# Second feed-forward loop of a decoder layer: sums kept in PSUM, down products a phase later, low parts of the down weights on VectorE

### Which function is being tuned?

```python
D_MODEL = 1024
D_FF = ((8 * D_MODEL // 3 + 127) // 128) * 128      # 2816

def _swiglu(x, w_gate, w_up, w_down):
    return (jax.nn.silu(x @ w_gate) * (x @ w_up)) @ w_down
...
    x = _layer_norm(DN_ALPHA * x + 0.5 * _swiglu(x, f2g, f2u, f2d), ln_g[2], ln_b[2])
```

### Which lines change?

The sums of gate and up are reduced into free columns of their PSUM banks instead of SBUF, and h is written over the gate sums in PSUM. The down products of the decode rows of phase f - 2 are issued among the gate products of phase f (before: those of f - 1 among the up products), and the count that frees a slot and a half of h is raised by these products. VectorE makes the low parts of the gate and down weights of f + 2 together at the end of phase f, in all phases; GpSimd keeps those of the up weights.

```diff
@@ -2145,7 +2145,9 @@
         m = Layout(nc, at["x2"])
         self.x = m.put("f2_x", [P, 2, KT, OWN], F32R)
         self.silu = [m.put(f"f2_silu{n}", [P, OWN]) for n in range(2)]
-        self.h = [m.put(f"f2_h{n}", [P, OWN]) for n in range(2)]
+        sums = slice(2 * OWN, 3 * OWN)
+        self.gate_sum, self.up_sum = ([core.banks[2 * n + j][:, sums] for n in range(2)] for j in (GATE, UP))
+        self.h = self.gate_sum
 
         self.h_split = [m.put(f"f2_h_split{n}", [P, 2 * OWN], F32R) for n in range(2)]
         assert m.at <= at["x2_end"]
@@ -2218,7 +2220,7 @@
 
     def on_pool(self, f, j):
 
-        return j == UP or (j == DOWN and f % 2 == 1)
+        return j == UP
 
     def wait_low(self, pe, f, j):
         on = self.on_pool(f, j)
@@ -2261,8 +2263,8 @@
                 mm = pe.matmul(high, self.low[s][:, j, k, :], self.x[:, 0, k, :], start=False, stop=True, skip_group_check=True)
                 if k == KT - 1:
                     mm.then_inc(self.gate_up, 1)
-                if f and j == UP and k % 2:
-                    self.down_decode(pe, f - 1, k // 2)
+                if f >= 2 and j == GATE and k % 2:
+                    self.down_decode(pe, f - 2, k // 2)
 
     def weights_down(self, f):
         s = f % SLOTS
@@ -2281,7 +2283,7 @@
         mm = pe.matmul(self.core.banks[6 + half][0:2 * DEC, :], self.h_split[f % 2][:, P:OWN + DEC],
                        self.weights_down(f)[part][:, 512 * half:512 * half + 512], start=f == 0 and part == 0,
                        stop=f == FT - 1 and part == 1)
-        if f == FT - 1 and n == 3:
+        if n == 3:
             mm.then_inc(self.downed, 1)
 
     def down_own(self, pe, f):
@@ -2296,7 +2298,8 @@
             pe.matmul(out, split[:, 0:P], w_hi[:, c], start=first, stop=False)
             pe.matmul(out, split[:, OWN + DEC:2 * OWN], w_hi[:, c], start=False, stop=False)
             mm = pe.matmul(out, split[:, 0:P], w_lo[:, c], start=False, stop=last)
-        mm.then_inc(self.downed, 1)
+        if last:
+            mm.then_inc(self.downed, 1)
 
     def fold_sums(self, pe):
 
@@ -2315,8 +2318,9 @@
             self.multiply(pe, f)
             if f >= 1:
                 self.down_own(pe, f - 1)
-        for n in range(4):
-            self.down_decode(pe, FT - 1, n)
+        for f in (FT - 2, FT - 1):
+            for n in range(4):
+                self.down_decode(pe, f, n)
         self.down_own(pe, FT - 1)
         self.fold_sums(pe)
 
@@ -2332,13 +2336,13 @@
         self.round(act, 1)
         for f in range(FT):
             act.wait_ge(self.summed, 2 * f + 1)
-            act.activation(self.silu[f % 2][:, :], self.silu[f % 2][:, :], ACT.Silu).then_inc(self.silu_done, 1)
+            act.activation(self.silu[f % 2][:, :], self.gate_sum[f % 2], ACT.Silu).then_inc(self.silu_done, 1)
             if f + self.AHEAD < FT:
                 self.round(act, f + self.AHEAD, (GATE, UP))
             act.wait_ge(self.h_done, f + 1)
             if f >= 2:
                 act.wait_ge(self.downed, f - 1)
-            act.activation(self.h_split[f % 2][:, 0:OWN], self.h[f % 2][:, :], ACT.Copy).then_inc(self.h_hi, 1)
+            act.activation(self.h_split[f % 2][:, 0:OWN], self.h[f % 2], ACT.Copy).then_inc(self.h_hi, 1)
             if f + self.AHEAD < FT:
                 self.round(act, f + self.AHEAD, (DOWN,))
         act.wait_ge(self.downed, FT)
@@ -2392,21 +2396,19 @@
         self.low_part(dve, 0, DOWN)
         self.lows(dve, 1, False)
         for f in range(FT):
-            for j, to in ((GATE, self.silu[f % 2]), (UP, self.h[f % 2])):
+            for j, to in ((GATE, self.gate_sum[f % 2]), (UP, self.up_sum[f % 2])):
                 _, both = self.parts(f, j)
                 dve.wait_ge(self.gate_up, 2 * f + j + 1)
-                dve.tensor_reduce(to[:, :], both.rearrange("p i n -> p n i"), AX.X, ALU.add).then_inc(self.summed, 1)
+                dve.tensor_reduce(to, both.rearrange("p i n -> p n i"), AX.X, ALU.add).then_inc(self.summed, 1)
             dve.wait_ge(self.silu_done, f + 1)
             dve.wait_ge(self.summed, 2 * f + 2)
-            dve.tensor_tensor(self.h[f % 2][:, :], self.silu[f % 2][:, :], self.h[f % 2][:, :], ALU.mult).then_inc(self.h_done, 1)
-            if f + self.AHEAD < FT:
-                self.low_part(dve, f + self.AHEAD, GATE)
+            dve.tensor_tensor(self.h[f % 2], self.silu[f % 2][:, :], self.up_sum[f % 2], ALU.mult).then_inc(self.h_done, 1)
             dve.wait_ge(self.h_hi, f + 1)
             split = self.h_split[f % 2]
             for x, to in ((slice(P, OWN), slice(OWN, OWN + DEC)), (slice(0, P), slice(OWN + DEC, 2 * OWN))):
                 dve.tensor_tensor(split[:, to], self.h[f % 2][:, x], split[:, x].bitcast(F32), ALU.subtract).then_inc(self.h_lo, 1)
-            if f + self.AHEAD < FT and not self.on_pool(f + self.AHEAD, DOWN):
-                self.low_part(dve, f + self.AHEAD, DOWN)
+            if f + self.AHEAD < FT:
+                self.lows(dve, f + self.AHEAD, False)
         dve.wait_ge(self.rows_loaded[1], 16)
         own, dec = self.norm3
         dve.wait_ge(self.downed, FT + 1)
```

### Where does the old version spend its time?

The page is one execution under the profiler, slowest core; times in us unless marked ns, Lnnn a source line. Parts: engine busy times, 40 slices in busy tenths (PEclk is TensorE's granted clock), DMA queues, the critical chain, the costliest instruction groups (busy, mean ns, idle before and its releaser), DMA issues.

```text
span 1078.6 us, 14530 instructions; the slowest of 8 cores (1068.3 to 1078.6 us)
## 1 busy us (share of the span) xinstructions
PE 990.4 (92%) x4950; PEld 818.4 (76%) x4950; DVE 657.0 (61%) x828; ACT 378.5 (35%) x485; POOL 505.6 (47%) x217
## 2 busy tenths in 40 slices
PE   4889999999999999976999999899879997899995
PEld 3668888888888888855778888688867766788884
DVE  2974655555465465453889987764462428777775
ACT  3613232332323323232362421433423304555542
POOL 2638658557665765623476543001340112455551
PEclk9999999999999999989999999999989998899998
DMA  7234653654545465699966733005722125866630
GB/s 217 80 85 151 185 181 108 200 166 142 190 143 170 156 182 182 167 244 276 264 227 194 197 118 117 1 26 169 234 78 63 52 98 195 281 229 232 230 117 23
DMA packets 52782, 171.73 MB, mean 159 GB/s; under 512 B 4303, under 2 KB 10071, under 8 KB 46823
## 3 DMA queue, kind: packets, MB, share of 16 engines
q1 hardware_dynamic: 52711, 170.80, 50.8%
HBM read 136.91 MB, written 33.88 MB: 158 GB/s over the span
## 4 chain that ended last, share of the span: by engine, by line
PE 74%; DVE 9%; DMA 6%; issue 6%; SPq 4%; ACT 1%; DVEq 0%; ACTq 0%
PE bank L709 12%; PE bank L711 12%; PE bank L710 12%; PE bank L800 4%; PE bank L802 4%; PE bank L801 4%; SPq L455 3%; DMA f_T_raw<-d_sums_rows 3%; PE bank L1317 3%; PE bank L1318 3%; PE bank L1319 3%; PE bank L2260 2%; DVE f_h_split L2407 2%; PE bank L2281 2%; DVE f_w_low L2216 2%
## 5 line engine op out<-in xcount | busy, mean ns | idle before, releaser
L617 POOL TENSOR_TENSOR f_w_low<-f_w_raw,f_w_hi 128x1024 fp32r<-128x1024 f32 x43 | 109.2, 2541 | 155.3 <-DVE f_s_raw L835 148.0
L2216 POOL TENSOR_TENSOR f_w_low<-f_w_raw,f_w_hi 128x1024 fp32r<-128x1024 f32 x33 | 82.0, 2497 | 103.6 <-ACT f_w_hi L2211 103.6
L623 POOL TENSOR_TENSOR f_s_low<-f_s_raw,f_s_hi 128x1024 fp32r<-128x1024 f32 x42 | 114.4, 2725 | 0.0
L2260 PE MATMUL bank<-f_x,f_w_hi 128*128 128x288 f32 x352 | 95.9, 343 | 2.7 <-DVE f_w_low L2216 1.9
L681 POOL TENSOR_TENSOR f_T_low<-f_T_raw,f_hi_T 128x1024 fp32r<-128x1024 f32 x20 | 53.6, 2689 | 75.4 <-ACT f_hi_T L518 75.4
L2261 PE MATMUL bank<-f_x,f_w_low 128*128 128x144 f32 x352 | 83.4, 237 | 0.0
L2261 PEld LDWEIGHTS bank<-f_x,f_w_low 128*128 128x128 f32 x352 | 70.9, 201 | 3.7
L2260 PEld LDWEIGHTS bank<-f_x,f_w_hi 128*128 128x128 f32 x352 | 70.0, 199 | 4.1 <-issue 3.2
L709 PE MATMUL bank<-x_split,f_w_hi 128*128 128x512 f32 x168 | 66.4, 395 | 2.7 <-ACT f_part L518 1.8
L709 PE MATMUL bank<-f_extra_hi,f_s_hi 128*128 128x512 f32 x168 | 66.6, 397 | 2.1 <-DVE f_extra_low L244 1.0
L2211 ACT ACTIVATE f_w_hi<-f_w_raw 128x1024 fp32r<-128x1024 f32 x66 | 66.7, 1045 | 0.0
(11 more groups left out here) (342 smaller groups left out, 2689.7 us busy)
## 6 DMA issues: line engine op xcount, KB each, us to landing
f_w_raw<-ffn_in SPq DMA_DIRECT2D x22, 1536.0 KB, 6.6
f_w_raw<-ffn_in SPq DMA_DIRECT2D x43, 512.0 KB, 6.0
h_rows<-f_h_full SPq DMA_DIRECT2D x22, 512.0 KB, 5.4
f_d_sums<-ffn_in SPq DMA_DIRECT2D x10, 1024.0 KB, 9.6
h_sums_rows<-f_h_sums SPq DMA_DIRECT2D x10, 1024.0 KB, 9.5
d_sums_rows<-f_d_sums SPq DMA_DIRECT2D x10, 1024.0 KB, 4.1
f_S_raw<-h_sums_rows SPq DMA_DIRECT2D x20, 512.0 KB, 5.9
f_T_raw<-d_sums_rows SPq DMA_DIRECT2D x20, 512.0 KB, 8.0
```

The costliest lines, as they stand in the source:

```text
L617: pool.tensor_tensor(flat(b_.w_lo[s][j]), flat(raw), flat(b_.w_hi[s][j]).bitcast(F32), SUB)\
L623: pool.tensor_tensor(b_.s_lo[s][:, x, :, :], b_.s_raw[s][:, x, :, :], b_.s_hi[s][:, x, :, :].bitcast(F32), SUB)\
L2216: eng.tensor_tensor(self.low[s][:, j, :, :], self.raw[s][:, j, :, :], self.high[s][:, j, :, :].bitcast(F32), ALU.subtract)\
L2260: pe.matmul(both, self.high[s][:, j, k, :], self.x[:, :, k, :], start=k == 0, stop=True, skip_group_check=k > 0)
```

### What were the times without the change?

| | |
|---|---|
| time, median of 3 runs | 1077.31 us (1076.08 to 1080.23) |
| span of the profiled execution, slowest core | 1078.6 us |
| span of the 8 cores | 1068.3 to 1078.6 us |
| TensorE busy over the span | 990.4 us, 92% |
| VectorE, GpSimd, ScalarE busy over the span | 657.0, 505.6, 378.5 us |
| TensorE and VectorE busy from 1000 to 1050 us | 45.46 and 38.14 of 50 us |

### What was predicted before the run?

VectorE's chain was to replace TensorE as the bound in 20 phases: about 20 x (7.5 - 6.86) = 13 us more, less 4.5 to 5 us at the loop's end, net 8 us slower: 1085 us, between 1074 and 1091.

### Faster or slower?

New time over old: 1.0053, so slower.

The changed kernel takes 1083.18 us (median); before it was 1077.31 us. The ratio is 1.0053, 95% interval 1.0037 to 1.0069: 4 to 7.4 us slower.

The account below looks back on a forecast made before the run.

Parts of the forecast that it names:

- The step on the hold: Second feed-forward loop: VectorE's SBUF-only weight subtractions wait for GpSimd's end; product and split of h, one PSUM operand, assumed not held.
- The terms of the sum: Phase after the change: 2.90 us to GpSimd's start, 2.39 its subtraction, 2 x 1.14 VectorE's weight subtractions: 7.57 us, perhaps 7.45.
- a fixed part of the held instruction: In VectorE's weight subtractions behind GpSimd: a part perhaps hidden by the hold, making the phase 7.45 us instead of 7.57.
- Twenty phases: The phases where VectorE's chain replaces TensorE as the bound: about 20 x (7.5 - 6.86) = 13 us more.
- The shorter end of the loop: Last two phases, without weights to prepare, TensorE entering ahead: 4.5 to 5 us saved of 13.1 us to the final sum.
- The net of 8 us: Whole kernel: 13 us more in 20 phases, less 4.5 to 5 us at the loop's end, giving 1085 us.
- The step that was off: Loop before the change: TensorE sets the 6.86 us phase, less one wait of about 0.77 us; alone it needs 6.1 us.

### Why was the prediction right, and where a step was off?

The forecast was slower, 1085 us, between 1074 and 1091; measured were 1083.18 us against 1077.31, slower by 0.5%. The prediction gave a chance of 0.24 to a time within 0.5% and 0.62 to a slower one; the interval of the ratio, 1.0037 to 1.0069, lies across that border, so the total alone decides little and the steps are judged one by one.

**Main cause.** The hidden width is walked in 22 phases, each from one gate reduction to the next. After the change each phase waits for VectorE's in-order chain: gate reduction, silu and two roundings on ScalarE, GpSimd's subtraction (which starts at 996.54 us, the second rounding having ended at 996.40), and then both of VectorE's weight subtractions, the first held until GpSimd's ends, before VectorE may begin the next gate reduction. That is 7.42 us a phase against 6.86 before, with 1.85 us of it spent behind GpSimd. With GpSimd taken out of the loop and its work given to VectorE the phase fell to 6.71 us, though VectorE then does more; with the gate weights' subtraction moved back ahead of the split of h, nothing else changed, it fell to 6.38 us and the loop from 158.6 to 137.1 us.

**The step on the hold was right.** Instructions with both operands in SBUF were forecast to be held, and it was assumed that those with one in PSUM are not. The weight subtractions, both operands in SBUF, are held: two take 4.20 us beside GpSimd and 2.35 us without it. The split of h, with one operand in PSUM, takes 0.37 us beside GpSimd's subtraction (996.68 us), and 2.56 us with both in SBUF (kernel before, 982.82 us). The multiplication takes 0.31 us in the changed kernel, but on the core read it never meets GpSimd's subtraction there. With the odd phases' down low parts given back to GpSimd it does, and takes 0.31 us as well; in the kernel before with only the late down products it was held, 1.47 us, with both operands in SBUF. The Trainium skill, "SBUF — State Buffer", section "Who interferes with whom", states that a VectorE instruction with two SBUF inputs contends with a GpSimd instruction that reads SBUF, and that one with at most one SBUF input, outside the 2-port performance modes, does not. These rows agree with it: 0.37 and 0.31 us with one SBUF input, 2.56, 1.47 and 4.20 us with two.

**The terms of the sum.** A phase was reckoned at 7.5 us, between 7.57 and 7.45, and 7.42 us was measured. GpSimd's start (2.87 us after the gate reduction) and its length (2.41) came as forecast; the two subtractions took 2.14 us from GpSimd's end (998.95) to the next reduction instead of 2 x 1.14. The prediction put such a difference down to a fixed part of the held instruction that the hold hides; no run shows what it is. Twenty phases were to cost 13 us more and cost 11.4. The shorter end of the loop was put at 4.5 to 5 us and gave 4.4. The net of 8 us was 7.0 on the profiled cores and 5.9 in the medians (4 to 7.4 by the interval).

**The step that was off: what bounded the loop before.** The prediction said that TensorE set the pace, less one wait a phase, so that without this wait it would run at 6.1 us. In the kernel before VectorE's order was already part of the loop. Each engine waited for the other: TensorE 15.4 us in all for the split of h, VectorE's up reduction 32.1 us for TensorE. In the phases looked at VectorE went from its last instruction straight to the next gate reduction (a subtraction begun at 992.29, 1.23 us long, the reduction at 993.43). What that order costs shows with the late down products put alone into the kernel before: TensorE's wait ahead of these products was taken away, and the phase came down to 6.37 us, not to 6.1, with VectorE's instructions still held by GpSimd. On the core read VectorE waited there for ScalarE alone from 970 to 1070 us, and never for TensorE. The loop got 8 to 12 us shorter, from about 152 us to between 139.3 and 143.9 us, end included. The forecast for the change did not suffer, since it replaced TensorE's pace by VectorE's chain anyway.

**The parts.** Late down products alone are a gain (ratio 0.990). What turns the change into a loss is where and how much VectorE subtracts: with the gate part put back ahead of the split of h the loop is 21.5 us shorter, with the odd down parts given back to GpSimd 10.5 us. The two were not undone together. The sums in PSUM were not run alone, so what they are worth in time is not shown; that they keep the split of h and the multiplication from being held is.

### What carries over to other kernels?

When two engines exclude each other, as VectorE and GpSimd do here with operands in SBUF, do not sum an engine's busy time to see whether work fits: follow its program order from one phase's first instruction to the next one's, with each hold at the point where it would occur. A small operation is best put ahead of the other engine's start, in a gap where the engine waits anyway; here the same subtraction, put back ahead of the two pieces of the split, took 21.5 us off a loop of 158.6 us. The holds of this case show in no list of waits, only as long durations of instructions that are short elsewhere.

### What did the runs show of the hardware?

With the odd phases' down low parts given back to GpSimd, a VectorE instruction that was held behind the first of two GpSimd instructions ran between them: it took 3.06 us, and GpSimd's pair took 5.74 us, where a pair with only VectorE's short split of h in between took 5.01 us in the kernel before. The VectorE instruction after the held one does not always get in as well: with the late down products alone, the second of two short instructions was in most phases done before GpSimd's second held it (2.56 us for the two), and in single phases of five cores it stood behind that one too (4.78 us).

And more work was faster: 3 subtractions on VectorE alone took 3.49 us, 2 beside GpSimd 4.20 us.
